# Backward decay logs stored to HBM in sweep 1 and read back in sweep 2, in a bidirectional gated-linear-attention block on 8 cores

## The diff under test

Sweep 1 already computes the backward decay logs of each tile. They now go into one buffer of 128 x 1024 bf16 (high and low part side by side), which is also stored to HBM, 256 KB a tile. Sweep 2 no longer computes the backward logs: it loads the 256 KB with the other inputs of the tile and feeds them to the same cumulative-sum matmuls. Everything behind the logs is unchanged. What `decay_logs` does, once per tile and direction:

```diff
@@ build_program
+    labs = nc.dram_tensor("s_lab", [NSEQ * NT, 128, D], BF16, kind=skind).ap()
@@ sweep 1
-            lahi = B(ph, "lahi1", [128, 512], BF16, 3)
-            lalo = B(ph, "lalo1", [128, 512], BF16, 3)
+            lahl = B(ph, "lahl1", [128, D], BF16, 3)
...
+                lahi_ap, lalo_ap = lahl(s)[:, 0:512], lahl(s)[:, 512:1024]
                 decay_logs(hT(s), hT.k(s), "b", RAt(s), RAt.k(s), RA3(s), RA3.k(s), la(s), la.k(s),
-                           lahi(s), lahi.k(s), lalo(s), lalo.k(s))
+                           lahi_ap, lahl.k(s), lalo_ap, lahl.k(s))
+                S.dma("sp", labs[b * NT + i], lahl(s)[:], "lahl1_%d" % (s % 3), reads=[lahl.k(s)])
...
@@ sweep 2
-            RAt = B(ph, "RAt2", [96, 128], F32, 4)
-            RA3 = B(ph, "RA32", [96, 128], BF16, 4)
+            RAt = B(ph, "RAt2", [96, 128], F32, 2)
+            RA3 = B(ph, "RA32", [96, 128], BF16, 2)
...
-            labh = B(ph, "labh", [128, 512], BF16, 2)
-            labl = B(ph, "labl", [128, 512], BF16, 2)
+            labhl = B(ph, "labhl", [128, D], BF16, 4)
...
-            lab = B(ph, "lab2", [128, 512], F32, 2)
...
                 S.dma("sp", vb(s)[:], vsc[b * NT + i], "vb2_%d" % (s % 4), writes=[vb.k(s)])
+                S.dma("sp", labhl(s)[:], labs[b * NT + i], "labhl_%d" % (s % 4), writes=[labhl.k(s)])
...
-                decay_logs(hTt, hTk, "b", RAt(2 * s + 1), RAt.k(2 * s + 1), RA3(2 * s + 1), RA3.k(2 * s + 1),
-                           lab(s), lab.k(s), labh(s), labh.k(s), labl(s), labl.k(s))
                 yield
-                for (lh, ll, cm, Epos, Eneg, dcy) in ((lafh, lafl, cumf, Ef, Enf, True),
-                                                      (labh, labl, cumb, Eb, Enb, False)):
+                for (lh, ll, lks, cm, Epos, Eneg, dcy) in (
+                        (lafh(s)[:], lafl(s)[:], [lafh.k(s), lafl.k(s)], cumf, Ef, Enf, True),
+                        (labhl(ls)[:, 0:512], labhl(ls)[:, 512:1024], [labhl.k(ls)], cumb, Eb, Enb, False)):
```

More of the change, by code:

```diff
@@ L637, in fbt @@
                 def fbt(e):
-                    e.matmul(ps_b, lhsT=cumb()[:], rhs=lahi(s)[:], start=True, stop=False)
-                    return e.matmul(ps_b, lhsT=cumb()[:], rhs=lalo(s)[:], start=False, stop=True)
-                S.op("pe", fbt, [cumb.k(), lahi.k(s), lalo.k(s)], pk_b)
+                    e.matmul(ps_b, lhsT=cumb()[:], rhs=lahi_ap, start=True, stop=False)
+                    return e.matmul(ps_b, lhsT=cumb()[:], rhs=lalo_ap, start=False, stop=True)
+                S.op("pe", fbt, [cumb.k(), lahl.k(s)], pk_b)
                 ps_d, pk_d = R.alloc(1)
@@ L644, in fd @@
                     for h in range(4):
-                        e.matmul(ps_d[:, 2 * h:2 * h + 2], lhsT=lahi(s)[:, h * 128:(h + 1) * 128],
+                        e.matmul(ps_d[:, 2 * h:2 * h + 2], lhsT=lahi_ap[:, h * 128:(h + 1) * 128],
                                  rhs=ind()[:], start=True, stop=False)
-                        i_ = e.matmul(ps_d[:, 2 * h:2 * h + 2], lhsT=lalo(s)[:, h * 128:(h + 1) * 128],
+                        i_ = e.matmul(ps_d[:, 2 * h:2 * h + 2], lhsT=lalo_ap[:, h * 128:(h + 1) * 128],
                                       rhs=ind()[:], start=False, stop=True)
                     return i_
-                S.op("pe", fd, [lahi.k(s), lalo.k(s), ind.k()], pk_d)
+                S.op("pe", fd, [lahl.k(s), ind.k()], pk_d)
                 act(En(s)[:], ps_b, AF.Exp, pk_b, [En.k(s)], scale=-1.0)
@@ L785, in sweep2_tile @@
                 hTt, hTk = hT(ls), hT.k(ls)
-                decay_logs(hTt, hTk, "f", RAt(2 * s), RAt.k(2 * s), RA3(2 * s), RA3.k(2 * s), laf(s), laf.k(s),
+                decay_logs(hTt, hTk, "f", RAt(s), RAt.k(s), RA3(s), RA3.k(s), laf(s), laf.k(s),
                            lafh(s), lafh.k(s), lafl(s), lafl.k(s))
-                decay_logs(hTt, hTk, "b", RAt(2 * s + 1), RAt.k(2 * s + 1), RA3(2 * s + 1), RA3.k(2 * s + 1),
-                           lab(s), lab.k(s), labh(s), labh.k(s), labl(s), labl.k(s))
                 yield
-                for (lh, ll, cm, Epos, Eneg, dcy) in ((lafh, lafl, cumf, Ef, Enf, True),
-                                                      (labh, labl, cumb, Eb, Enb, False)):
+                for (lh, ll, lks, cm, Epos, Eneg, dcy) in (
+                        (lafh(s)[:], lafl(s)[:], [lafh.k(s), lafl.k(s)], cumf, Ef, Enf, True),
+                        (labhl(ls)[:, 0:512], labhl(ls)[:, 512:1024], [labhl.k(ls)], cumb, Eb, Enb, False)):
                     ps_b, pk_b = R.alloc(1)
@@ L796, in fb @@
                         for h in range(4):
-                            e.matmul(ps_b[:, h * 128:(h + 1) * 128], lhsT=lh(s)[:, h * 128:(h + 1) * 128],
+                            e.matmul(ps_b[:, h * 128:(h + 1) * 128], lhsT=lh[:, h * 128:(h + 1) * 128],
                                      rhs=cm()[:], start=True, stop=False)
-                            i_ = e.matmul(ps_b[:, h * 128:(h + 1) * 128], lhsT=ll(s)[:, h * 128:(h + 1) * 128],
+                            i_ = e.matmul(ps_b[:, h * 128:(h + 1) * 128], lhsT=ll[:, h * 128:(h + 1) * 128],
                                           rhs=cm()[:], start=False, stop=True)
                         return i_
-                    S.op("pe", fb, [lh.k(s), ll.k(s), cm.k()], pk_b)
+                    S.op("pe", fb, lks + [cm.k()], pk_b)
                     act(Epos(s)[:], ps_b, AF.Exp, pk_b, [Epos.k(s)], bias=LNQ)
```

## What the kernel has to compute

```python
h = _rmsnorm(x, norm_g) * (1.0 + scale[:, None, :]) + shift[:, None, :]
(q, k, v, z_gla, ra_f, ra_b, ...) = _split_cols(h @ w_in, IN_SPLITS)
log_a_f = jnp.maximum(jax.nn.log_sigmoid(ra_f @ alpha_fw_w + alpha_fw_b) / GLA_TAU, LOG_DECAY_FLOOR)
log_a_b = jnp.maximum(jax.nn.log_sigmoid(ra_b @ alpha_bw_w + alpha_bw_b) / GLA_TAU, LOG_DECAY_FLOOR)
# _gla_chunked, one direction
b = jnp.cumsum(log_a.reshape(B, H, N, C, dk), axis=3)
q_t = q * jnp.exp(b); k_t = k * jnp.exp(-b); k_end = k * jnp.exp(b_last - b)
attn = jnp.where(mask, jnp.einsum('bhntd,bhnsd->bhnts', q_t, k_t), 0.0)
# o = attn @ v + q_t @ state, with state <- exp(b_last) * state + k_end^T v
```

## Baseline

| what | value |
|---|---|
| time, two runs | 2180.4 and 2347.45 us (median 2263.93) |
| profiled execution, its own time | 2175.28 us |
| span of the profile (core 4, the slowest) | 2173.7 us |
| spans of the 8 cores | 2123.2 to 2173.7 us |
| mean granted TensorE clock, core 4 / the others | 0.902 / 0.929 to 0.934 |
| busy on core 4: PE, DVE, ACT | 1886.0 (87%), 1238.4 (57%), 1293.9 (60%) us |
| DMA traffic of a core | 214.49 MB, mean 99 GB/s |
| stretch 600 to 1300 us (inside sweep 2) | 14 pairs of tiles, 50 us each |

### Profiler output for the unedited kernel

How to read it: one execution, slowest core, us unless ns; L and a number is a source line. 1 busy time by engine, 2 the same in 40 slices (tenths; PEclk the granted TensorE clock), 3 DMA queues, 4 the chain that set the end, 5 groups by cost and what they waited for, 6 DMA issues and landing times. The chain is left out here.

```text
span 2173.7 us, 36087 instructions; the slowest of 8 cores (2123.2 to 2173.7 us)
## 1 busy us (share of the span) xinstructions
PE 1886.0 (87%) x12168; PEld 953.6 (44%) x12168; DVE 1238.4 (57%) x2315; ACT 1293.9 (60%) x2430; POOL 24.1 (1%) x42
## 2 busy tenths in 40 slices
PE   4766888787898899989989965999999999999997
PEld 0123333344455555545545532444444444444443
DVE  0155766766666666665666641555555555555554
ACT  0055776665556555555655533677776777677765
POOL 1000000000000000000000000000000000000000
PEclk9768888888888888888888887999999999999999
DMA  9475443325755541111221018212222222221221
GB/s 198 121 194 165 141 136 122 119 91 142 126 102 118 132 125 69 60 59 61 80 75 49 35 38 355 69 69 68 69 68 68 78 78 74 77 69 69 69 68 39
DMA packets 86541, 214.49 MB, mean 99 GB/s; under 512 B 14476, under 2 KB 15598, under 8 KB 84438
## 3 DMA queue, kind: packets, MB, share of 16 engines
q1 hardware_dynamic: 67384, 180.16, 24.5%
q0 software_dynamic: 18400, 23.63, 8.1%
q10 hardware_dynamic: 576, 8.39, 0.9%
HBM read 169.19 MB, written 81.26 MB: 115 GB/s over the span
## 5 line engine op out<-in xcount | busy, mean ns | idle before, releaser
L414 ACT ACT_TABLE_LOAD x257 | 329.7, 1283 | 171.4 <-PE psp L1048 82.3
L665 PE MATMUL psp<-Wv,hT 128*128 128x512 bf16 x512 | 133.1, 413 | 24.6 <-ACT En L414 14.8
L973 PE MATMUL psp<-Wbr,ogT 128*128 128x512 bf16 x512 | 143.1, 443 | 6.5 <-ACT ogT L414 5.3
L895 DVE SCALAR_TENSOR_TENSOR T<-T,decf,psp 128x256 f32<-128x256 f32 x256 | 107.1, 473 | 71.0 <-PE psp L885 71.0
L933 PE MATMUL psp<-Wz,hT 128*128 128x512 bf16 x512 | 142.5, 435 | 1.2 <-DVE T L895 1.2
L1048 PE MATMUL psp<-Wu,hT 128*128 128x512 bf16 x512 | 123.1, 384 | 15.1 <-DMA Wu<-s_wst 13.8
L1048 PE MATMUL psp<-Wvs,hT 128*128 128x512 bf16 x512 | 122.4, 384 | 15.6 <-DMA Wvs<-s_wst 15.6
L908 ACT ACTIVATE Sf<-T,decf 128x256 bf16<-128x256 f32 x248 | 105.7, 497 | 41.9 <-DVE T L895 41.9
L712 ACT ACTIVATE Sb<-T,dec 128x256 bf16<-128x256 f32 x248 | 104.0, 498 | 42.6 <-DVE T L699 38.6
L699 DVE SCALAR_TENSOR_TENSOR T<-T,dec,psp 128x256 f32<-128x256 f32 x256 | 105.5, 474 | 37.9 <-PE psp L689 37.2
L1059 PE MATMUL psp<-Wo,mrgT 128*128 128x512 bf16 x512 | 122.3, 383 | 1.3 <-ACT mrgT L414 1.3
(11 more groups left out here) (173 smaller groups left out, 3354.9 us busy)
## 6 DMA issues: line engine op xcount, KB each, us to landing
xt<-x SPq DMA_DIRECT2D x64, 512.0 KB, 3.7
hT<-s_hts SPq DMA_DIRECT2D x64, 256.0 KB, 3.1
s_ygla<-ysb SPq DMA_DIRECT2D x32, 512.0 KB, 2.9
ygl<-s_ygla SPq DMA_DIRECT2D x32, 512.0 KB, 3.3
out<-ot SPq DMA_DIRECT2D x32, 512.0 KB, 2.9
s_sbw<-Sb SPq DMA_DIRECT2D x62, 256.0 KB, 2.1
SbL<-s_sbw SPq DMA_DIRECT2D x30, 512.0 KB, 5.0
wa<-w_ada SPq DMA_DIRECT2D x8, 1536.0 KB, 13.1
```

Of the source, the lines that this page charges most:

```text
L414: S.op("act", lambda e: e.activation(out=out_ap, in_=in_ap, func=func, **kw), reads, writes)
L665: i_ = e.matmul(ps_v, lhsT=hT(s)[:, kc, :], rhs=Wv()[:, kc, n_ * 512:(n_ + 1) * 512], start=(kc == 0), stop=(kc == 7))
L895: i_ = e.scalar_tensor_tensor(out=T(b)[:, h * 256:(h + 1) * 256], in0=T(b)[:, h * 256:(h + 1) * 256], scalar=dprev[:, 2 * h + pcol:2 * h + ...
L973: i_ = e.matmul(ps_y, lhsT=ogT(s)[:, kc, :], rhs=Wbr()[:, kc, n_ * 512:(n_ + 1) * 512], start=(kc == 0), stop=(kc == 7))
```

## Timing with the edit

Run time went down by 1.8%.

| | before | after |
|---|---|---|
| time, median of the runs | 2183.7 us | 2142.5 us |
| ratio after / before | | 0.9818, 95% interval 0.9802 to 0.9834 |
| profiled execution, its own time | 2175.28 us | 2142.7 us |
| spans of the 8 cores | 2123.2 to 2173.7 us | 2116.9 to 2140.8 us |
| median core of each die | 2130.9 and 2131.7 us | 2131.5 and 2134.5 us |

A forecast was written before the change was run, and what follows sets the result against it. TensorE was taken to set the pace of sweep 2. From 2180.4 us, minus 24.6 (TensorE work), plus 7 (holes), minus 3 (DVE and ACT), plus 1 (store) gave 2161 us, range 2128 to 2188.

The forecast's parts named there:

- Over 32 tiles that is 24.6 us: Sweep 2: the eight backward matmuls and one 512-column matmul removed per tile free 0.77 us of TensorE, 24.6 us in all.
- 7 us are lost: Sweep 2: half of the removed backward matmul groups leave an unfilled 0.45 us hole before the ogT copy, costing 7 us.
- The wait for og: Sweep 2: TensorE's wait shared with DVE and ACT, 30.8 us in ten pairs, hanging on an unchanged pair tail.
- A new order: Sweep 2, other side: worse scheduler order grows the 30.8 us wait by half, costing 25 us; with clock loss, 2203 us.
- Three big DVE operations and three small ones ... 3 us in all.: Sweep 2: these and two ACT operations go per tile; they only shorten the shared TensorE wait, gaining 3 us.
- 1 us in sweep 1: Sweep 1: the added traffic, with 32 more issues on the sync queue, costs 1 us.
- only what the change takes from TensorE counts in full: Sweep 2: TensorE sets the pace, busy 90 of 100 us, against 63 for DVE and 55 for ACT.
- a risk of 0.02 to the bad side: Sweep 2, other side: TensorE's clock, 0.86, sinks by 0.02, costing 17 us; with a worse order, 2203 us.

## Afterwards

### Why the prediction was right on the range and off by half in size

The prediction said 2161 us with a range of 2128 to 2188 and 0.80 for "within 2%"; measured were 2142.5 us, 1.8% less than 2183.7. The direction and the class came true and the gain was twice what was forecast (41 us against 19), but it did not come the way the sum had it. The sum had every core gain 19 us; the typical core (one of those that do not stand out) gained nothing, and the kernel gained because its slow cores went away. That the time still fell into the range, 2.5 us from the border of "faster by over 2%", was luck.

**The main cause of the measured outcome.** The time is that of the slowest core. In the kernel before, one to five cores of eight (none in one execution of eleven) fall into a pattern in which TensorE runs a second stretch at half speed (1.2 instead of 2.4 GHz) in every pair of tiles of sweep 2. By the granted clock that is 217 us at half speed instead of 71, and 772 us for the sweep instead of 722; such a core takes 2174 to 2198 us where the typical ones take 2117 to 2142. In the changed kernel no core does, in nine executions: sweep 2 takes 711 to 721 us on all of them. With only the store added to the kernel before, and sweep 2 untouched, slow cores were there in all four executions and the kernel took 2182.4 us. With the backward log work of sweep 2 removed but the order of instructions of the kernel before kept ("old order" below), none was left at that level in three executions, and the kernel took 2158.2 us. In the one execution of the kernel before that had no slow core, it took 2138.8 us: against that the change gains nothing.

**"Over 32 tiles that is 24.6 us", the removed TensorE work.** This term was counted in full and was mis-sized. On a typical core sweep 2 went from 721.5 us on the mean to 717.2 us, and sweeps 1 and 3 took about 2 us more each. The matmuls did go (288 in the profile), but TensorE was as long busy as before, 626.5 against 624.3 us, because its granted clock in sweep 2 fell from 0.95 to 0.91. The runs divide this loss in two:

| sweep 2 on one typical core (core 1) | length | TensorE busy | TensorE idle | at half clock |
|---|---|---|---|---|
| kernel before | 722 us | 624 us | 98 us | 71 us |
| backward DVE and ACT work out, all matmuls in, old order | 724 us | 634 us | 90 us | 124 us |
| backward TensorE work out too, old order | 718 us | 620 us | 98 us | 121 us |
| changed kernel (the same work out, new order) | 714 us | 626 us | 88 us | 122 us |

The two rows in the middle come from two chips, on which the kernel before had the same clocks (0.929 to 0.936 on its typical cores). The fall of the clock comes with the first step, in which no matmul is missing. Removing the matmuls then left the clock alone, and 8.5 of the 14.5 us by which TensorE was less busy came back as idle time. Putting the TensorE work back into the changed kernel cost 14 us in the slowest core and 11 us in sweep 2 on the mean of the cores. Through all this the pace of a typical core hardly moved: in the middle of sweep 2 a pair of tiles took 44.4 us before, 44.4 to 44.7 without the DVE and ACT work, 44.4 to 44.6 without the matmuls as well, and 44.0 to 44.6 in the changed kernel, of it at half speed 3.4, about 7, about 7 and 6.5 to 8.2 us. Why the pace stays while the work shrinks is not shown.

The Trainium skill, "TensorE: Matmul & The Clock Gate", section "What's actually happening", says that the array runs throttled by default and that activity releases the throttle. The traces agree only in part: a half-speed stretch sets in around a wait (on core 1 before, 1.5 us behind the wait of 3.1 us) and ends in busy work. But the share of busy time does not tell how much clock is lost: with the DVE and ACT work out TensorE was busier (634 of 724 us, against 624 of 722) and its clock was lower (0.91 against 0.95).

**"7 us are lost", half of the removed groups leaving an unfilled hole.** In size this was about right in the old order: there, TensorE was 8.5 us longer idle without the matmuls than with them, the DVE and ACT work being out in both. In the changed kernel such holes are not seen: idle time is 88 us, 10 us less than before.

**"The wait for og", the gated output tile, "which the change leaves as it is."** This was wrong in its premise. The scheduler made another order from the shorter list: the wait fell from about 3.1 to 1.75 us a pair, and a new one of 1.26 us came behind it, for the ACT copy of the transposed tile. A new order was named as a risk to the bad side only; the slowest core was about 16 us better with it (2158.2 us in the old order, 2142.5 in the new), while the typical core was about the same (720 and 717 us for sweep 2). These two kernels were not run side by side.

**"Three big DVE operations and three small ones ... 3 us in all."** With only the DVE and ACT work out and every matmul in its old place the kernel took 2168.6 us, ratio 0.9929 (0.9847 to 1.001): a gain of about 15 us that the interval doesn't set clear of none. A slow core was there in two of four executions. On a typical core the waits did get shorter, by 8 us of idle time, and the clock took it back. The prediction had no term for that.

**"1 us in sweep 1" for the store.** About right: sweep 1 took 389 us with it and 386 without, with cores spread over 384 to 392 us either way, and the reload was never waited for.

**The step that failed** is the first one, "only what the change takes from TensorE counts in full": the sum was made for one core at an unchanged granted clock, 0.86 in sweep 2, as if that were the kernel's. The spans of the cores before had core 4 at 2173.7 us with a clock of 0.902 and the next at 2139.7 us with 0.929. Those 34 us were on offer and no term spoke of them; the clock was priced only as a risk of 0.02 to the bad side.

**What stays open.** Why a given core falls into the slow pattern in one execution and not in the next, and which of the three parts (TensorE work, DVE and ACT work, order) is needed to end it. The runs that differ in one part differ by 10 to 16 us in the slowest core, with ranges that partly overlap (2150.9 to 2159.7 us without and 2150.9 to 2175.6 us with the matmuls, in the old order), and none of the parts was shown to do it alone. With the long wait filled with matmuls and all of the old work in place it was absent too, in two executions (2147.5 us). Why the clock fell on the typical core when DVE and ACT work went is open as well; the added load of 256 KB a tile is a rival that was not run by itself.

### What to carry to other kernels

When one core stands out among cores that do the same work, compare its granted clock and its half-speed stretches with those of a typical core before any sum is made, and look at several executions: here one of eleven had no slow core and was as fast as the changed kernel. What breaks the pattern of the slow core shortens the kernel, by 34 us or more here; work taken from the typical core may not. On a TensorE that switches between its two speeds, removed work, of DVE and ACT too, is worth its length only if the clock holds without it. So look at the waits that remain, and close or fill them together with the change (here 41 us for the change alone and about 77 us with the waits filled, ratio 0.9646).

### What the runs showed of the hardware that was not expected

- The same program, on cores with the same load, settles for nearly a whole sweep of 16 pairs into one of two patterns: 44.4 us a pair with 3.4 us of it at half speed (a granted clock of 0.96), or 47.8 us a pair with 13.7 us at half speed (0.86).
- TensorE's clock can be lower with less work on DVE and ACT: with all matmuls in their old places and 32 x 256 KB more to load it was 0.91 instead of 0.95 in sweep 2 of a typical core, and the sweep took 724 instead of 722 us.
- A half-speed stretch does not need a wait of 3 us right before it. With that wait filled (0.29 us left), the stretch came 2 us behind a wait of 1.11 us, and sweep 2 still had 66 to 74 us at half speed, as before (70 or 71). The Trainium skill, "TensorE: Matmul & The Clock Gate", section "A second HAM failure mode: psum-queue depth-cycling", tells of a clock that goes to and fro between its two levels because of frequent short idles. This trace agrees in that no wait near the stretch is longer than 1.11 us; the cause that the section gives, cycling through PSUM banks, is not tested here.
- Added matmuls can make a kernel faster: 12 useless ones per pair took the changed kernel from 2142.5 to 2103.5 us.
